# First block's weights loaded in f32 and cast on chip, decode taps one step later, loads moved out of the convolution

**Profiler page.** How to read it: one execution, slowest core, us unless ns; L and a number is a source line. 1 busy time by engine, 2 the same in 40 slices (tenths; PEclk the granted TensorE clock), 3 DMA queues, 4 the chain that set the end, 5 groups by cost and what they waited for, 6 DMA issues and landing times.

```text
span 1016.3 us, 17724 instructions; the slowest of 8 cores (1002.1 to 1016.3 us)
## 1 busy us (share of the span) xinstructions
PE 929.4 (91%) x5654; PEld 503.8 (50%) x5654; DVE 533.9 (53%) x979; ACT 471.6 (46%) x956; POOL 216.6 (21%) x182
## 2 busy tenths in 40 slices
PE   1889999999889999999999999989769988999995
PEld 1445555555444444444544445445446655644442
DVE  3577556565436555555544444444235433257778
ACT  3673222222336666666564454552223422667454
POOL 0000000000102222222000000008515631049193
PEclk9998999999899999999999999999979988999999
DMA  7645996620113344434111111544978997774355
GB/s 177 148 112 99 160 162 105 105 42 1 49 48 108 125 134 129 135 111 155 54 43 45 45 42 43 98 104 121 185 170 158 204 172 173 173 196 118 113 185 209
DMA packets 60821, 120.81 MB, mean 119 GB/s; under 512 B 6622, under 2 KB 40447, under 8 KB 58653
## 3 DMA queue, kind: packets, MB, share of 16 engines
q1 hardware_dynamic: 50717, 75.47, 26.4%
q0 software_dynamic: 10016, 44.23, 22.6%
HBM read 108.32 MB, written 40.63 MB: 147 GB/s over the span
## 4 chain that ended last, share of the span: by engine, by line
PE 76%; DMA 7%; ACT 6%; SPq 4%; DVE 3%; issue 3%; ACTq 0%; DVEq 0%
PE ps L677 20%; PE ps L719 17%; PE ps L938 6%; PE ps L798 6%; PE ps L788 6%; PE ps L975 5%; PE ps L998 5%; DMA ud<-sb_uc 4%; SPq L523 2%; PE ps L952 2%; SPq L464 1%; DMA sb_xr<-x 1%; DMA sb_scct<-scct 1%; ACT sb_xn L1069 1%; PE ps L821 1%
## 5 line engine op out<-in xcount | busy, mean ns | idle before, releaser
L677 PE MATMUL ps<-sb_hT,sb_Wsc 128*128 128x416 bf16 (+1 forms) x1280 | 228.9, 342 | 4.7 <-DVE sb_hT L1356 4.6
L719 PE MATMUL ps<-sb_rr,sb_hT 128*128 128x512 bf16 (+1 forms) x816 | 185.5, 382 | 1.2 <-ACT sb_vbf L1119 1.2
L677 PEld LDWEIGHTS ps<-sb_hT,sb_Wsc 128*128 128x128 bf16 x1280 | 126.4, 99 | 105.9 <-issue 10.7
L719 PEld LDWEIGHTS ps<-sb_rr,sb_hT 128*128 128x128 bf16 (+1 forms) x816 | 77.5, 98 | 91.8 <-issue 8.5
L938 PE MATMUL ps<-sb_hT,sb_rr 128*128 128x416 bf16 (+1 forms) x640 | 113.0, 338 | 0.7 <-DVE sb_uc L1624 0.7
L626 POOL TENSOR_TENSOR sb_Wcv<-sb_eye,sb_wtap 128x1280 bf16<-128x1280 f32 x32 | 74.8, 2374 | 68.3 <-DMA sb_wtap<-wtap 40.5
L938 PEld LDWEIGHTS ps<-sb_hT,sb_rr 128*128 128x128 bf16 x640 | 62.5, 98 | 48.9 <-issue 0.8
L1624 DVE SCALAR_TENSOR_TENSOR sb_uc<-ps,sb_smalls,sb_sg 128x416 bf16<-128x416 f32 (+1 forms) x40 | 37.8, 946 | 65.4 <-ACT sb_sg L1282 65.4
L952 PE MATMUL ps<-sb_X,sb_Wcv 128*128 128x256 bf16 x320 | 45.6, 297 | 23.9 <-DVE sb_ystage L1633 14.5
L788 PE MATMUL ps<-sb_Wob,sb_yT 128*128 128x512 bf16 (+1 forms) x272 | 65.4, 384 | 0.0
L549 POOL DMA_DIRECT2D sb_s0r<-sgla x32 | 23.0, 720 | 182.3 <-DVE sb_yT L1395 85.8
(11 more groups left out here) (228 smaller groups left out, 1372.3 us busy)
## 6 DMA issues: line engine op xcount, KB each, us to landing
sb_xr<-x SPq DMA_DIRECT2D x16, 512.0 KB, 5.9
sb_xt<-x SPq DMA_DIRECT2D x16, 512.0 KB, 4.1
sb_s0r<-sgla POOLq DMA_DIRECT2D x32, 256.0 KB, 3.2
glas<-sb_s0r POOLq DMA_DIRECT2D x32, 256.0 KB, 3.1
x1d<-sb_xt SPq DMA_DIRECT2D x16, 512.0 KB, 2.9
sb_rr<-x1d SPq DMA_DIRECT2D x16, 512.0 KB, 7.3
yd<-sb_ystage SPq DMA_DIRECT2D x64, 128.0 KB, 3.1
sb_ybl<-yd SPq DMA_DIRECT2D x32, 256.0 KB, 5.2
```

Of the source, the lines that this page charges most:

```text
L677: mm = pe.matmul(bk(key)[:, :n], Wsc[c % 3][:, g, kc, :], hT[:, kc, 416 * b:416 * b + n], start=(kc == 0), stop=(kc == 7))
L719: mm = pe.matmul(bk((nm, t))[:nt(t), :], hT[:, kc, col0(t):col0(t) + nt(t)], WG[nm][:, kc, :], start=(kc == 0), stop=(kc == 7))
```

**Old kernel.**

- time, median of 3 runs: 1017.68 us
- the profiled execution: time, span of its slowest core: 1017.58 us, 1016.3 us
- TensorE (PE) busy: 929.4 us (91%)
- VectorE (DVE), ScalarE (ACT), GpSimd (POOL) busy: 533.9, 471.6, 216.6 us
- PE busy of 290 to 600 us (most of P2): 299.2 of 310 us
- PE busy of 700 to 760, 760 to 800, 800 to 860 us (stage C): 45.5 of 60, 39.96 of 40, 51.1 of 60 us
- granted clock of TensorE in these three: 0.89, 1.00, 0.90
- DMA share in these three: 0.77, 0.87, 0.87
- PE busy of 920 to 970 us: 50.0 of 50 us

**Computes.**

```python
def even_layer(h, s0, buf, ...):                  # layer 0
    q, k, v, g, a_low, hb, gate_b, gate_c, z_b = _split(h @ w_in, EVEN_SPLITS)
    log_a = log_sigmoid(a_low @ w_gate_up + b_gate_up) / 16
    o, s_new = gla_mix(q, k, v, log_a, s0)        # S_t = diag(a_t) S_{t-1} + k_t^T v_t, o_t = q_t S_t
    o = rmsnorm(o, gla_norm_g) * silu(g)
    y, new_buf = causal_dwconv(gate_c * hb, buf, w_sconv)          # width 3
    y = gate_b * y * silu(z_b)
    return concatenate([o, y]) @ w_out, s_new, new_buf

def odd_layer(h, buf, ...):                       # layer 1
    a, a_gate, z = split(h @ w_in + b_in, 3)
    u = a * sigmoid(a_gate)
    y, new_buf = causal_dwconv(u, buf, w_dw)      # width 31; new_buf: the last 30 rows
    y = silu(layernorm(y + b_dw)) * silu(z)
    return y @ w_out + b_out, new_buf

# x = x + even_layer(rmsnorm(x)); x = x + odd_layer(rmsnorm(x)); return rmsnorm(x)
# for x_prompt (8, 2048, 1024) from zero states, and for x_sample (128, 1, 1024) from given states
```

**Change tried.**

- Block 0's weights no longer come by the casting DMA: four f32 loads stand in SyncE's queue behind the x tiles 0, 1 and 2 and ahead of x tile 3, and VectorE copies each to bf16 (the first copy ahead of the last of the first four hT tiles, the others behind it). ScalarE does one Ln at its start, before any data has come.
- P2's PSUM banks are taken one further in their rotation; VectorE makes kms earlier in the step (in two places, behind the state updates); in the last step the second half of the yT product runs ahead of the transpose of om.
- Stage C: the load of fgbc and of the residual rows xo 4 to 7 stand behind the second load of the convolved rows; the copy of the decode tokens' old rows (ccs from scc) is issued in step 8 of P2. The products of scct are made one block later, the last three in block step 8.
- The counters of the carried rows (dve_hout) become one.

```diff
@@ -127,6 +127,7 @@
     xr = [sb("xr%d" % i, [128, 1024], F32, esB) for i in range(3)]
+    wst = rr[:, 4096:8192].rearrange("p (g k n) -> p g k n", g=4, k=8)
     xn0 = [sb("xn0%d" % i, [128, 1024], BF16, esB) for i in range(3)]
@@ -256,10 +257,14 @@
                 r8(("P" + nm, c, b))
+    HNO = {}
+    for c, b in P1NO:
+        if b < 4:
+            HNO[c, b] = len(HNO) + 1
     n5 = [0]
...
     def r5(key):
-        U.take(key, n5[0] % 5)
+        U.take(key, (n5[0] + 1) % 5)
         n5[0] += 1
@@ -311,10 +316,13 @@
         r5(("out0", t))
+        if t == 15:
+            r5(("out1", t))
         r5(("omT", t))
...
             r5(("a", t + 2))
-        r5(("out1", t))
+        if t < 15:
+            r5(("out1", t))
         if t < 14:
@@ -413,7 +421,11 @@
         sp.dma_start(out=smalls[:, 0:32], in_=D["smalls"][:, 0:32]).then_inc(S("smalls_in"), 16)
-        for t in range(1, 17):
+        sp_x0(1)
+        sp_x0(2)
+        for g in range(4):
+            sp.dma_start(out=wst[:, g], in_=D["w_sc"][0, :, g]).then_inc(S("wst_in%d" % g), 16)
+        for t in range(3, 17):
             sp_x0(t)
@@ -431,6 +443,8 @@
         for t in range(16):
+            if t == 8:
+                sp.dma_start(out=D["ccs"][:, 0:29, :], in_=D["scc"][:, 1:30, :]).then_inc(S("out_ccs"), 16)
             for n in range(2):
@@ -471,13 +485,9 @@
                 sp.dma_start(out=scct[:], in_=D["scct"]).then_inc(S("scct_in"), 16)
-            if c == 3:
-                sp.wait_ge(S("out_glap"), 16)
-                sp.dma_start(out=fgbc, in_=D["fgbc"]).then_inc(S("fg_in"), 16)
-            if c == 5:
-                sp.dma_start(out=D["ccs"][:, 0:29, :], in_=D["scc"][:, 1:30, :]).then_inc(S("out_ccs"), 16)
             sp.wait_ge(*is_full(("cg", c, 4)))
-            sp.dma_start(out=xo[c], in_=rows(x1d, c // 4, c % 4)).then_inc(S("xo_row%d" % c), 16)
+            if c < 4:
+                sp.dma_start(out=xo[c], in_=rows(x1d, 0, c)).then_inc(S("xo_row%d" % c), 16)
         for i in range(2):
@@ -487,6 +497,10 @@
         sp.dma_start(out=boutbc[:], in_=D["boutbc"]).then_inc(S("boutbc_in"), 16)
+        for c in range(4, 8):
+            sp.dma_start(out=xo[c], in_=rows(x1d, 1, c - 4)).then_inc(S("xo_row%d" % c), 16)
+        sp.wait_ge(S("out_glap"), 16)
+        sp.dma_start(out=fgbc, in_=D["fgbc"]).then_inc(S("fg_in"), 16)
         for L in range(2, 5):
@@ -537,11 +551,7 @@
                 pool.wait_ge(*is_full(("P" + nm, c - 3, 4)))
-        if c == 0:
-            for i in range(2):
-                pool.dma_start(out=Wsc[0][:, 2 * i:2 * i + 2], in_=D["w_sc"][0, :, 2 * i:2 * i + 2]).then_inc(S("wsc_half%d" % i), 16)
-        else:
-            pool.dma_start(out=Wsc[c % 3][:], in_=D["w_sc"][c]).then_inc(S("wsc_in%d" % (c % 3)), 16)
+        pool.dma_start(out=Wsc[c % 3][:], in_=D["w_sc"][c]).then_inc(S("wsc_in%d" % (c % 3)), 16)
 
@@ -549,7 +559,6 @@
     def pool_A():
-        pool_wsc(0)
         pool.wait_ge(S("dve_xn"), 5)
@@ -560,6 +569,7 @@
         pool_wsc(4)
+        pool.wait_ge(S("dve_cast"), 4)
         pool.dma_start(out=wv, in_=D["w_v"]).then_inc(S("w_in_v"), 16)
@@ -670,8 +680,8 @@
             key = ("P" + nm, c, b)
-            if (c, b) == (0, 0) and g % 2 == 0:
-                pe.wait_ge(S("wsc_half%d" % (g // 2)), 16)
+            if (c, b) == (0, 0):
+                pe.wait_ge(S("dve_cast"), g + 1)
             pe.wait_ge(*is_free(key))
@@ -914,10 +924,13 @@
             pe_out_y(t, 0)
+            if t == 15:
+                pe_out_y(t, 1)
             pe_omT(t)
...
                 pe_low(t + 2)
-            pe_out_y(t, 1)
+            if t < 15:
+                pe_out_y(t, 1)
             pe_out_o(t, 0)
@@ -1086,6 +1099,7 @@
         act.wait_ge(S("dve_consts"), 1)
+        act.activation(out=ssq2[:, 17:18], in_=one_t[:], func=AF.Ln)
         for kind, c, b in p1_reads():
@@ -1350,6 +1364,11 @@
 
+    def dve_cast(g):
+
+        dve.wait_ge(S("wst_in%d" % g), 16)
+        dve.tensor_copy(out=Wsc[0][:, g], in_=wst[:, g]).then_inc(S("dve_cast"), 1)
+
     def dve_hT(t):
@@ -1368,12 +1387,12 @@
         if b > 0:
-            dve.wait_ge(S("dve_hout%d" % c), b)
+            dve.wait_ge(S("dve_hout"), HNO[c, b - 1])
         dve.tensor_copy(out=u[:, 0:2], in_=uh[:, c, :]).then_inc(S("dve_hin"), 1)
...
         if b < 4:
-            dve.tensor_copy(out=uh[:, c, :], in_=u[:, 416:418]).then_inc(S("dve_hout%d" % c), 1)
+            dve.tensor_copy(out=uh[:, c, :], in_=u[:, 416:418]).then_inc(S("dve_hout"), 1)
         else:
@@ -1410,7 +1429,10 @@
                     dve_hT(t - 1)
+                dve_cast(0)
                 dve_hT(3)
+                for g in range(1, 4):
+                    dve_cast(g)
             elif kind == "n":
@@ -1557,6 +1579,8 @@
                 dve_state(4 * t + 1)
+                if t < 7:
+                    dve_kms(2 * t + 2)
             if t == 8:
@@ -1583,6 +1607,8 @@
                 dve_state(4 * t + 3)
+                if t < 7:
+                    dve_kms(2 * t + 3)
             if t in (10, 11):
@@ -1604,9 +1630,6 @@
             dve_out(t, 1)
-            if t < 7:
-                dve_kms(2 * t + 2)
-                dve_kms(2 * t + 3)
 
@@ -1714,10 +1737,10 @@
                     dve_u(c, b)
-                if 2 <= c < 8 and b == 3:
-                    dve_taps_s(c - 2)
-                if c >= 7 and b == 4:
-                    dve_taps_s(c - 1)
+                if 3 <= c < 8 and b == 3:
+                    dve_taps_s(c - 3)
+                if c == 8 and b >= 2:
+                    dve_taps_s(c + b - 5)
                 if (c, b) == (8, 4):
```

**Estimate beforehand.** The prediction took TensorE to bound the kernel. Its terms, 10 + 7 + 3 + 4 + 1.7 + 1, were given as about 26 us; discounting 3 us for the queue's other limits gave 995 us, range 985 to 1006 us.

**Outcome.** The edit saved 1.4% of the run time.

The changed kernel took 1002.3 us (median of 4 runs, 999.36 to 1003.36) beside 1017.67 us of the kernel before. The ratio is 0.9855 with a 95% interval of 0.982 to 0.9889, so the change saves 15 us, between 11 and 18 us. The profiled execution took 999.36 us, with a span of 998.1 us on its slowest core (core 5, as in the profile before).

What follows compares the result with a forecast made beforehand.

Steps and rivals of the forecast that it cites:

- the outcome held most likely, faster by over 2%: Whole kernel: faster by over 2%, chance 0.60, against 0.37 for within 2% and 0.03 for slower by over 2%.
- The stall for ystage ends, 4 us come back as a wait for X, a gain of 10 us: Stage C: TensorE's 13.9 us wait for ystage ends with scct products one block later; about 4 us return, gain 10 us.
- the give-back: Stage C: the next u block's store queues behind the scct load, returning about 4 us as a wait for X.
- With the loads gone, 7 us of the later X waits go: Later in stage C: with the ccs copy and residual rows gone from the convolution, 7 us of 9.4 us X waits go.
- The two terms: Stage C: 10 us from the ended ystage stall and 7 us from later X waits, added in the sum.
- the strongest way to the other side: Stage C's pace set by DMA queues, stalls returning as X waits, and the fourth x tile 5 us later: 1021 us.
- Less idling lifts the clock, 3 us: Stage C: less idling lifts the granted clock of 0.89 and 0.90, gaining 3 us on the slowed matmuls.
- The waits for kms give 4 us, that for om 1.7 us: P2: kms waits of 5.3 us mostly go, 4 us; a product before om's transpose fills 1.7 of 3.5 us.
- The opening is near neutral, 1 us gained: Opening: second x tile comes sooner, but the first projection needs the fourth, behind 2 MB of weights; 1 us gained, casts included.
- The moved loads cost nothing behind the convolution: The moved loads, 2.5 MB, stand ahead of layer norm inputs where TensorE has projections to do, so cost nothing.
- the 5.7 us counted in P2: P2: the prediction's gains of 4 us from the kms waits and 1.7 us from the om wait.

**Why the prediction was right in its time and wrong in its terms.**

The main cause of the 15 us: two parts of the change, each worth about half. In P2, kms made earlier in VectorE's order and one product put ahead of a transpose shorten waits of TensorE by 5.0 and 1.75 us in the mean of the cores; this part alone measured a ratio of 0.9928, 7 us. In the convolution, the scct products one block later and the loads taken out of SyncE's queue, together, cut TensorE's waits for ystage and X from 18.7 to 9.1 us in the mean of the cores. Neither of these two does it alone: the later products alone measured a ratio of 1.0026, the moved loads alone 0.9971. The two without anything else shortened the mean span of a core by 8.8 us (997.1 beside 1005.9 us of the kernel before on the same chip, interval 6.2 to 11.4 us), where the two measured alone, +2.4 and -3.0 us in the same measure, would sum to a gain of 0.6 us.

The prediction forecast 995 us, 985 to 1006 us. The measured 1002.3 us lies in that range; the forecast of 23 us was half as large again as the 15 us found, and the outcome held most likely, faster by over 2%, did not come. The terms sum to 26.7 us where the prediction says about 26, which changes little. Point by point:

- **The stall for ystage ends, 4 us come back as a wait for X, a gain of 10 us.** The mechanism was right and the sizes were not. VectorE's idle 14.58 us ahead of the first product of scct fell to nothing, and TensorE's wait of 13.9 us with it. That the store of the next u block would stand behind the scct load was right too: it was issued 1.6 us behind it and landed after 19.58 us, and with the scct load cut in half after 12.07 us. But the give-back was taken at the first block alone: there 7.9 us came back on the slowest core and 5.0 us in the mean of the cores, near the 4 us foreseen. What was left out is the blocks behind it: the late store leaves SyncE without slack, as its program waits for each store to land before it issues the loads of X, the y rows and then the next store. The next three stores landed after 11.85, 13.23 and 10.99 us, each issued right behind the y rows of the block before or a residual row; they were issued 22.5 and 23.1 us apart, where stores that were on time in the kernel before stood 20.2 us apart (766.07, 786.24, 806.42 us). In the kernel before, VectorE's stall had let the queue drain: the same store was issued some 14 us later there, behind the landed load, and X could be loaded 5.8 us after it (743.88 to 749.63 us). With the products moved alone most of the stall, 11.0 us of waits for ystage in the mean, came back as waits for X (7.1 to 16.5 us), only 4.5 us of them at the first block, and the time did not fall. So the step that failed is the 10 us given to the products by themselves.

- **With the loads gone, 7 us of the later X waits go.** Moved alone, the loads measured 3 us (a ratio of 0.9971), with X waits down from 7.1 to 2.3 us in the mean of the cores. In the changed kernel that room goes to the queue's catching up, so the wait for X ends at 8.7 us and not near 4 us. The two terms were added, to 17 us, as if each had its own wait; they share one queue, and together the waits for ystage and X fell by 9.8 us on the slowest core (23.9 to 14.1 us), in the mean of the cores from 18.7 to 9.1 us. What the prediction named as the strongest way to the other side, that removed stalls return as waits for X, took place in part.

- **Less idling lifts the clock, 3 us.** On the slowest core TensorE's granted clock over the convolution rose from 0.93 to 0.96 and its busy time fell by 3.0 us; in the mean of the cores the busy time fell by 1.1 us, so the 3 us are not shown for the cores at large. And the first step of P2 ran at 0.90 in place of 0.94 on this core and took 1.8 us more; the cores of all kernels differ there (0.84 to 0.95 between 276 and 318 us), with or without the change, so no part of the change is shown to cause it.

- **The waits for kms give 4 us, that for om 1.7 us.** For kms right, and more: its waits, 5.0 us, are gone, and the steps that have them took 166.5 in place of 172.0 us in the mean of the cores. For om the wait did fall by 1.75 us, but 0.9 us came back at once as a wait for omTf, the input of the product behind it. In the mean the last step became 0.9 us shorter (27.0 to 26.2 us). On the slowest core it became 1.65 us shorter, but in part by another path: behind the long wait of before, the second eight matmuls of the yT product had run slowed (2.93 us, the first eight 1.89 us), and in the changed kernel, ahead of the wait, they did not. So that core met the 1.7 us by luck.

- **The opening is near neutral, 1 us gained.** Neutral it was, without the 1 us. The second x tile came sooner, but the first projection waits for the fourth, which now stands behind the f32 weights: the first projection started at 25.4 us in place of 25.2 us in the mean. With the opening of before put back into the changed kernel the ratio was 0.9846 beside 0.9855, the same within some 3 us. The four copies on VectorE took 0.69 us or less each, near the 0.75 us estimated.

- **The moved loads cost nothing behind the convolution.** Right: from the end of the convolution to the end of the span it took 134.6 us before and 133.6 us after.

- **The other side: stalls return as waits for X and the fourth x tile lands 5 us later, 1021 us.** The price is not worked out: 5 us on the 1017.7 us of before, less the 5.7 us counted in P2, would be 1017 us. The first half of it came in part; the late tile cost 0.2 us in the mean of the cores.

One page bears on this, in two places. The Trainium skill, "DMA: Bandwidth & Descriptors", section "Queues, rings and completion order", says that each DMA engine consumes the descriptors of a queue in ring order. The trace agrees as far as it goes: the same store of u landed after 19.58 us behind the whole scct load and after 12.07 us behind half of it; no run here tells this order from the sharing of the engines. The same page of the Trainium skill, section "Rules for kernel authors", advises to issue a DMA early and wait on it late. The trace agrees for the engine that waits (14.58 us of VectorE's idle time to none), but with this alone the time did not fall (1.0026), because what stood behind the load in the queue waited in its place.

What stays open: whether splitting scct is worth time was not separated from the spread (a ratio of 0.9832 beside 0.9855, with the waits for X down from 8.7 to 4.7 us), and whether the late stores wait for their place in SyncE's queue or for the DMA engines.

**What to carry to other kernels.**

When a stall is removed, ask what the stall had been giving time to: here an idle VectorE had let a queue drain, and the wait moved to the next transfer in that queue. Terms that end in the same queue could not be added here (+2.4 and -3.0 us alone, -8.8 us together); price them together, and follow the first late transfer through the blocks behind it, not only to the next one. The small waits on no shared queue, the seven for kms, arrived in full (5.0 us of waits, 5.4 us of time). A wait that shrinks can pass part of itself to the next one on the same chain, as om's did to omTf's, so read on to the next instruction that could wait.

**What was not expected of the hardware.**

How far the landing of one kind of transfer moves with what stands ahead of it. The DMA issues of the kernel before (queue, count, size, median us from issue to landing):

```profile
ud<-sb_uc SPq DMA_DIRECT2D x8, 512.0 KB, 6.7
...
sb_X<-ud SPq DMA_DIRECT2D x64, 64.0 KB, 3.1
```

and with the later products alone:

```profile
ud<-sb_uc SPq DMA_DIRECT2D x8, 512.0 KB, 12.3
...
sb_X<-ud SPq DMA_DIRECT2D x64, 64.0 KB, 2.6
```

The stores of u took nearly twice as long at the median, and up to 20.95 us, with the same bytes moved in all; the X loads, which are issued only after such a store has landed, took no longer. In the changed kernel the medians are 9.1 and 2.6 us. So the delay sits in the stores, issued right behind loads of 512 to 1920 KB or the y rows.
